# A hybrid decoder step in float32 on one core: block reads split over three queues, two weight loads moved in SP's order, normalisation rows and vectors fetched in steps

**Profile.** How to read it: one execution, slowest core, us unless ns; L and a number is a source line. 1 busy time by engine, 2 the same in 40 slices (tenths; PEclk the granted TensorE clock), 3 DMA queues, 4 the chain that set the end, 5 groups by cost and what they waited for, 6 DMA issues and landing times.

```text
span 1831.8 us, 35999 instructions
## 1 busy us (share of the span) xinstructions
PE 1724.0 (94%) x13797; PEld 1676.3 (92%) x13797; DVE 754.8 (41%) x1161; ACT 582.2 (32%) x830; POOL 197.9 (11%) x381
## 2 busy tenths in 40 slices
PE   5999989999999998999999978888899999979996
PEld 5999989999999998988999878888899999979996
DVE  3233223332222214454443556663453444445585
ACT  4333233332222213333333322343232333323431
POOL 0000000000000010000000057247300000010000
PEclk9999999999999978999999998999999999989998
DMA  9455555554444253222223545455623444586673
GB/s 270 137 152 149 162 155 150 149 149 144 137 137 124 65 166 95 67 80 64 66 78 104 162 109 151 121 142 136 165 75 94 127 137 139 148 265 167 175 221 110
DMA packets 352166, 249.39 MB, mean 136 GB/s; under 512 B 17101, under 2 KB 333971, under 8 KB 351026
## 3 DMA queue, kind: packets, MB, share of 16 engines
q1 hardware_dynamic: 335234, 207.38, 40.5%
q0 software_dynamic: 16848, 40.91, 7.2%
HBM read 230.03 MB, written 27.03 MB: 140 GB/s over the span
## 4 chain that ended last, share of the span: by engine, by line
PE 49%; DVE 4%; DMA 2%; SPq 2%; issue 2%; ACT 2%; DVEq 1%; POOLq 0%; POOL 0%; PEldq 0%; ACTq 0%; PEld 0%
PE bank L657 7%; PE bank L658 7%; PE bank L659 7%; PE bank L673 3%; PE bank L674 3%; PE bank L675 3%; PE bank L1062 3%; PE bank L1063 3%; PE bank L1064 3%; PE bank L851 2%; SPq L434 1%; DVE wl L645 1%; DMA wst<-in_w_out 1%; ACT wh L640 1%; PE bank L938 1%
## 5 line engine op out<-in xcount | busy, mean ns | idle before, releaser
L657 PE MATMUL bank<-xh,wh 128*128 128x260 f32 x1952 | 566.5, 290 | 0.3 <-issue 0.3
L658 PE MATMUL bank<-xl,wh 128*128 128x260 f32 x1952 | 556.0, 285 | 0.0
L659 PE MATMUL bank<-xh,wl 128*128 128x260 f32 x1952 | 555.5, 285 | 0.0
L645 DVE TENSOR_TENSOR wl<-wst,wh 128x2048 fp32r<-128x2048 f32 (+1 forms) x141 | 288.9, 2049 | 361.1 <-ACT wh L640 361.0
L657 PEld LDWEIGHTS bank<-xh,wh 128*128 128x128 f32 x1952 | 373.5, 191 | 0.9 <-issue 0.7
L658 PEld LDWEIGHTS bank<-xl,wh 128*128 128x128 f32 x1952 | 373.1, 191 | 0.0
L659 PEld LDWEIGHTS bank<-xh,wl 128*128 128x128 f32 x1952 | 372.6, 191 | 0.0
L640 ACT ACTIVATE wh<-wst 128x2048 fp32r<-128x2048 f32 (+1 forms) x141 | 243.0, 1723 | 138.7 <-PE bank L659 104.3
L1062 PE MATMUL bank<-xh,wh 128*128 128x264 f32 (+1 forms) x512 | 148.2, 289 | 11.7 <-DVE wl L645 11.7
L673 PE MATMUL bank<-xh,wh 128*128 128x260 f32 x512 | 155.7, 304 | 0.0
L674 PE MATMUL bank<-xl,wh 128*128 128x260 f32 x512 | 145.6, 284 | 0.0
(11 more groups left out here) (320 smaller groups left out, 2412.1 us busy)
## 6 DMA issues: line engine op xcount, KB each, us to landing
wst<-in_w_in SPq DMA_DIRECT2D x77, 1024.0 KB, 5.7
wst<-in_w_out SPq DMA_DIRECT2D x32, 1024.0 KB, 6.0
stage<-in_cache_cmp_k SPq DMA_DIRECT2D x128, 128.0 KB, 2.1
stage<-in_cache_cmp_v SPq DMA_DIRECT2D x128, 128.0 KB, 2.1
merge_gates<-sig POOLq DMA_DIRECT2D x32, 260.0 KB, 2.4
sig<-merge_gates POOLq DMA_DIRECT2D x32, 260.0 KB, 2.9
wst<-in_w_up_pool SPq DMA_DIRECT2D x16, 512.0 KB, 4.3
wst<-in_w_up_nsa SPq DMA_DIRECT2D x16, 512.0 KB, 4.2
```

The costliest lines, as they stand in the source:

```text
L645: dve.tensor_tensor(wl[:, b, 0:k], wst[:, b, 0:k], wh[:, b, 0:k].bitcast(F32), ALU.subtract).then_inc(w_lo[b], 1)
L657: pe.matmul(bank[:, 0:HALF], wh[:, b, k, :], hi[:, rows], start=(at == 0), stop=False)
L658: pe.matmul(bank[:, 0:HALF], wh[:, b, k, :], lo[:, rows], start=False, stop=False)
L659: last = pe.matmul(bank[:, 0:HALF], wl[:, b, k, :], hi[:, rows], start=False, stop=end)
```

**Old kernel.**

| | us |
|---|---|
| median of 3 runs | 1837.46 (1833.54 to 1839.86) |
| the profiled execution, its own time | 1833.37 |
| its span, first to last instruction | 1831.8 |
| PE busy in it | 1724.0 (94%) |
| mean granted clock of TensorE in it | 0.969 of full |
| moved by DMA | 249.39 MB |

**Task.**

```
h = x @ w_in + b_in               # x: 520 rows of 2048; w_in: 2048 x 9752
u, z_pool, q, kv, g_nsa, z_nsa, g_mrg = split(h)
A: trailing means of u over 2/4/8/16 rows, minus u; a linear map per group; times silu(z_pool); @ w_up_pool
B: per head sigmoid(g_nsa)-weighted sum of three attentions, times silu(z_nsa); @ w_up_nsa
     compressed: softmax(q kc) vc, kc/vc = silu(blocks of 32 cached rows @ w1) @ w2
     selected:   the 16 best blocks of 64 cached rows, ranked by the compressed scores
     window:     the last 512 cached rows
y = LayerNorm(ALPHA * x + (sigmoid(g_A) * A + sigmoid(g_B) * B) @ w_out) * ln_g + ln_b
```

**Patch.**

- **Barrier 1** is gone as a wait: PE, ACT, DVE and POOL still signal phase (later barriers count on it), and PE waits for xl instead.
- **Start.** SP asks for the second weight block after two slots of pages, ahead of the other two slots and w1. In the first key sequence ACT and DVE split it behind their four copies, not between the second and the third. DVE's first two sequences of each kind are written out ahead of the loop.
- **Keys to values.** SP asks for buffer 1's block ahead of the pages of value sequence 0 and of w1, not behind them.
- **Block reads.** SP and POOL read 6 of a head's 8 blocks, ACT the other two of both heads (load_rest), each from its own registers. The last block of the second key tile of a sequence is not read and not turned (its scores were not used before either). ACT starts at t = 6, once gather_ready is there, and then reads for tile t + 3 in tile t.
- **DVE.** rank_blocks moves from t = 0 to t = 1. The reciprocal is taken over 16 rows; the other 496 are multiplied by the constant 1/w in the instruction that subtracts.
- **POOL.** selw is built ahead of the block reads, the row numbers are 16 and come ahead of them too, and the pooling state is read two tiles later.
- **Normalisation.** gvec moves to the place of vc and is fetched in the first gate step. xs and two pieces of the upper rows are asked for at once, and the other pieces, bvec and the lower rows (now in four pieces) one by one as the units of buffer 0 are evacuated. DVE waits for each piece of the lower rows. Its last loop is written out.

```diff
@@ sync: start @@
             for slot in range(4):
                 load_pages(cache_cmp_k, slot * 4, slot, stage, page_in)
+                if slot == 1:
+                    load_unit(1, 0, gate_unit(1), first=True)
             sp.dma_start(w1[:, :, :], cmp_w1_k[0].rearrange("j d e -> d j e")).then_inc(w1_in, 16)
-            load_unit(1, 0, gate_unit(1), first=True)
@@ sync: keys to values @@
                     load_unit(0, 4, gate_unit(8))
+                    load_unit(1, 4, gate_unit(9))
                     load_sequence(cache, 0, 29)
                     sp.wait_ge(acc_ready, NB)
                     sp.dma_start(w1[:, :, :], cmp_w1_v[0].rearrange("j d e -> d j e")).then_inc(w1_in, 16)
-                    load_unit(1, 4, gate_unit(9))
@@ block reads @@
+        def load_chosen(eng, regs, cache, n, h, first, last, signal):
+            slot, base = n % 4, n // 2 * 32 + h * 16 + n % 2 * 8
+            eng.load(regs[0:last - first], row_offs.bitcast(I32)[:, base + first:base + last])
+            for r in range(first, last):
+                at = eng.snap(regs[r - first], min_val=0, max_val=2 * NPHYS - 1)
+                eng.dma_start(stage8[r % 2 * 64:r % 2 * 64 + 64, slot, r // 2, h * HD:(h + 1) * HD],
...
-                        load_chosen(cache_slc_k, f - W_END, f % 4)
+                        load_chosen(sp, block_regs, cache_slc_k, f - W_END, 0, 0, 6, k_in)
...
-                load_chosen(cache_slc_k, f - W_END, f % 4)
-                if f == W_END + 1:
+                load_chosen(pool, block_regs, cache_slc_k, f - W_END, 1, 0, 6, kp_in)
+                if f == W_END + 3:
                     pool.dma_start(snat, state_pool[0].rearrange("b j c -> (b j) c")).then_inc(pool_in, 16)
@@ scalar @@
+            def load_rest(cache, n, last=8):
+                for h in range(NKV):
+                    load_chosen(act, block_regs, cache, n, h, 6, last, k_in)
...
                 out_keys(t)
+                if t == 6:
+                    act.wait_ge(gather_ready, 1)
+                    load_rest(cache_slc_k, 0)
+                if 6 <= t < K_END - 3:
+                    load_rest(cache_slc_k, t + 3 - W_END, 8 - (t + 3) % 2)
...
                     values_hi(t + 1)
+                if VW_END <= t + 3 < V_END:
+                    load_rest(cache_slc_v, t + 3 - VW_END)
@@ scalar, first key sequence (vector likewise) @@
+                first = kv + par == 0 and isinstance(r, int) and r == 0
+                if not first:
+                    split_hi(act, 1 - par, fill + par, first=True)
                 out_pages(2)
                 out_pages(3)
+                if first:
+                    split_hi(act, 1, 0, first=True)
@@ barrier 1, on each of the four engines @@
-            barrier(pe, 1)
+            pe.sem_inc(phase, 1)
+            pe.wait_ge(x_lo, KD + 1)
@@ vector @@
-                        dve.tensor_scalar(invw, inv, float(w), None, ALU.min)
+                        dve.tensor_scalar(first_inv, first_rows, float(w), None, ALU.min)
...
-                    dve.tensor_tensor(src[:, 8:], src[:, 8:], invw, ALU.mult)
+                    dve.tensor_tensor(src[:, 8:24], src[:, 8:24], first_inv, ALU.mult)
+                    dve.scalar_tensor_tensor(rows[:, 16:], src[:, 24:], 1.0 / w, rows[:, 16:], ALU.mult, ALU.subtract)
                     dve.drain()
-                    dve.tensor_tensor(rows, src[:, 8:], rows, ALU.subtract)
+                    dve.tensor_tensor(rows[:, 0:16], src[:, 8:24], rows[:, 0:16], ALU.subtract)
...
-                if t == 0:
+                if t == 1:
                     rank_blocks()
@@ gpsimd: output projection @@
+            fetch_gates(0)
+            pool.wait_ge(yts, 8)
+            pool.dma_start(gvec[:, :], bass.AP(ln_g.tensor, ln_g.offset, [[0, P], [1, D]])).then_inc(ln_in, 16)
...
             pool.dma_start(xs[:, :], x_sample.rearrange("b s c -> (b s) c")).then_inc(xs_back, 16)
-            for c in range(4):
-                pool.dma_start(xn[:, 2:4, cols], x_rows[:, 2:4, cols]).then_inc(res_in[c], 16)
-            pool.dma_start(gvec[:, :], bass.AP(ln_g.tensor, ln_g.offset, [[0, P], [1, D]])).then_inc(ln_in, 16)
-            pool.dma_start(bvec[:, :], bass.AP(ln_b.tensor, ln_b.offset, [[0, P], [1, D]])).then_inc(ln_in, 16)
-            pool.dma_start(xn[:, 0:2, :], x_rows[:, 0:2, :]).then_inc(ln_in, 16)
+            fetch_rows(0, 0)
+            for i in range(0, 7):
+                pool.wait_ge(evac[0], 57 + i)
+                if i % 2 == 0 and i < 6:
+                    fetch_rows(0, i // 2 + 1)
+                if i == 5:
+                    pool.dma_start(bvec[:, :], bass.AP(ln_b.tensor, ln_b.offset, [[0, P], [1, D]])).then_inc(ln_in, 16)
+            fetch_rows(1, 0)
+            for c in range(1, 4):
+                pool.wait_ge(evac[0], 62 + 2 * c)
+                fetch_rows(1, c)
```

More of the change, by code:

```diff
@@ L260, in ended, with chosen_tile @@
             return range(parts_before(t) // 8 if t else 0, after // 8)
+        def chosen_tile(f):
+            return W_END <= f < K_END or f >= VW_END
         def landed(t):
[L264 removed]
+            return 16 * sum((8 if f < K_END and f % 2 else 10) if chosen_tile(f) else 1 for f in range(t % 4, t + 1, 4))
         def wait_tile(eng, t):
             eng.wait_ge(k_in[t % 4], landed(t))
[L269 to L271 removed]
+            if chosen_tile(t):
+                eng.wait_ge(kp_in[t % 4], 16 * 6 * sum(chosen_tile(f) for f in range(t % 4, t + 1, 4)))
+        def load_chosen(eng, regs, cache, n, h, first, last, signal):
[4 more added lines that the diff above has]
+                eng.dma_start(stage8[r % 2 * 64:r % 2 * 64 + 64, slot, r // 2, h * HD:(h + 1) * HD],
+                              blocks_of(cache)[bass.ds(at, 1), :, h, :].rearrange("o p d -> p (o d)")
+                              ).then_inc(signal[slot], 16)
         def blocks_of(cache):
@@ L425, in load_window @@
                              ).then_inc(k_in[slot], 16)
-            block_regs = [sp.alloc_register(f"block{r}") for r in range(8)]
-            def load_chosen(cache, n, slot):
-                sp.load(block_regs, row_offs.bitcast(I32)[:, n // 2 * 32 + n % 2 * 8:n // 2 * 32 + n % 2 * 8 + 8])
-                for r in range(8):
-                    at = sp.snap(block_regs[r], min_val=0, max_val=2 * NPHYS - 1)
-                    sp.dma_start(stage8[r % 2 * 64:r % 2 * 64 + 64, slot, r // 2, 0:HD],
-                                 blocks_of(cache)[bass.ds(at, 1), :, 0, :].rearrange("o p d -> p (o d)")
-                                 ).then_inc(k_in[slot], 16)
+            block_regs = [sp.alloc_register(f"block{r}") for r in range(6)]
             def load_filler(k):
@@ L547, in _ @@
             pool.drain().then_inc(const_ready, 1)
+            pool.wait_ge(step, C + 3)
+            pool.memset(selw, 1.0)
+            pool.drain()
+            for g, w in enumerate(POOL_W):
+                select(selw[:, g, :], ALU.is_ge, w - 16, [[-CTX, NB]], 1, 0.0)
+                select(selw[:, g, :], ALU.is_ge, CTX - 1, [[CTX, NB]], -1, 0.0)
+            pool.drain().then_inc(const_ready, 1)
             pool.wait_ge(step, C + 9)
@@ L550, in _ @@
                                pattern=[[1, NSEL], [-1, NSEL]], channel_multiplier=0).then_inc(tie_cut, 1)
-            block_regs = [pool.alloc_register(f"block{r}") for r in range(8)]
-            def load_chosen(cache, n, slot):
-                pool.load(block_regs, row_offs.bitcast(I32)[:, n // 2 * 32 + 16 + n % 2 * 8:n // 2 * 32 + 24 + n % 2 * 8])
-                for r in range(8):
-                    at = pool.snap(block_regs[r], min_val=0, max_val=2 * NPHYS - 1)
-                    pool.dma_start(stage8[r % 2 * 64:r % 2 * 64 + 64, slot, r // 2, HD:2 * HD],
-                                   blocks_of(cache)[bass.ds(at, 1), :, 1, :].rearrange("o p d -> p (o d)")
-                                   ).then_inc(kp_in[slot], 16)
+            block_regs = [pool.alloc_register(f"block{r}") for r in range(6)]
+            pool.wait_ge(step, C + 10)
+            pool.iota(first_rows.bitcast(I32), pattern=[[1, 16]], base=1, channel_multiplier=0)
+            pool.drain().then_inc(const_ready, 1)
             pool.wait_ge(gather_ready, 1)
@@ L1300, in _ @@
             act.wait_ge(o_out, 16)
+            block_regs = [act.alloc_register(f"block{r}") for r in range(2)]
+            def load_rest(cache, n, last=8):
+                for h in range(NKV):
+                    load_chosen(act, block_regs, cache, n, h, 6, last, k_in)
             def end_unit(k):
@@ L1436, in _ @@
             split_lo(dve, 0, 0)
-            barrier(dve, 1)
+            dve.sem_inc(phase, 1)
             def at(tensor, i):
@@ L1916, in high_step @@
                 if n == 0:
-                    dve.wait_ge(ln_in, 48)
                     spreads(2, 5)
@@ L1942, in _ @@
                     J = i * 2 + b - 1
+                    if J >= 16 and J % 4 == 0:
+                        dve.wait_ge(res_in[J // 4 - 4], 32)
```

(7 more changed lines are left out.)

81 lines of the change are left out of this document (41 added, 40 removed).

**After the run.** New time over old: 0.9614, so faster.

The changed kernel takes 1765.75 us (median of four runs, 1762.04 to 1766.46), against 1835.5 for the kernel before in the same set (four runs, 1832.97 to 1839.86): a ratio of 0.9614 with a 95% interval of 0.9589 to 0.9638. A second set gave 1763.95 (five runs) and 0.9609, 0.9590 to 0.9628. The forecast was 1765, range 1752 to 1785. The profiled execution took 1766.1 us with a span of 1764.6, so 67.2 us less than the span before, where the sum said 70.

The account below looks back on a forecast made before the run. PE, busy 1724.0 of 1831.8 us, bounds the kernel; only its idle and slow time can go. Waits 58.1 plus slow clock 13.4, less 1.5, take 70 off 1833.4: 1763.4, median forecast 1765, range 1752 to 1785.

Parts of the forecast that it names:

- Start: PE's 6.35 us wait for DVE's copy of slot 2 ends; gain 6.3, down to 4 if w1 is late.
- the sum: All gains added: waits 58.1 and slow clock 13.4, less 1.5 for small waits, 70 us off the profiled execution.
- Key tiles: Selected key tiles: khl waits give 12.8, tile 12's lateness 6.6, less 2 for ACT's reads; 17.4 us.
- the check on L938: Sign of being right: of PE's 17.7 us waiting for khl in the key tiles, some 4 to 5 remain.
- The ranking: Key tiles: moving rank_blocks behind DVE's khl of tile 1 removes PE's whole first khl wait, 3.3 us.
- The 4.3: Key tiles: PE's second khl wait, from DVE awaiting POOL's row numbers, then the 3.35 us reciprocal; all 4.3 go.
- Value tiles: SP's reads set 6.2 us a tile; shared out, PE's 5.2 sets the pace; gain 15, from 8 to 16.
- the sign against part 5: Value tiles' forecast is wrong if ACT's khl comes late without a DMA ending its wait, or ACT's reads exceed 0.8.
- the rule cited: Output projection: DMA engines change queues only at packet ends; later pieces and bvec each delay loads 1 to 3 us.
- All nine stretches of the sum: Half-clock stretches behind waits the change touches: PE busy 37.01 us in them, costing 18.5 us more than full speed.
- ACT becomes the bound: Rival, value tiles: ACT's reads wait 0.4 for SP's, 6.3 us a tile, 18 us more, 1783; chance 0.13.
- Slower than before: Rival, key and value tiles: ACT's reads cost some 1.6 us each and hold up its activations, 1850; chance 0.03.

Follow-up runs that it names:

- barrier_and_selw_back: The changed kernel with barrier 1 between all engines again and POOL building selw behind its reads of tile 11 again: 1770.72 us.
- whole_rows_back: The changed kernel with row numbers (behind tile 9's reads), minimum and reciprocal 512 wide again, and whole-row multiplication and subtraction: 1774.03 us.

**Why the prediction was right.**

The cures took the waits away much as the sum says, and most of the ledger is the sum's own terms. That the total is so near is in part luck: a cost that the sum does not have, 4.1 us for turning the odd key tiles, is half hidden by waits that gave a little more than forecast. PE's idle time fell by 53.8 us, where the sum has 53.0 (58.1 less the 5.1 of slow clock that is inside its value term) and takes off 1.5. PE's busy time fell by 13.4, where the sum has 18.5. The median hit to 0.75 us owes something to chance too: the changed kernel's own profiled execution took 1766.1, where the sum said 1763.4.

- **Barrier.** 0.9 (0.2 to 1.8) was forecast. Undoing it costs 1.2 us at the unit's first matmul and 0.3 to 1.6 behind the start, by how long the half clock lasts. This agrees with the range and does not test the 0.9.
- **Start.** The gain is right, 9.2 with barrier and clock against 9.8 (10.6 with the kernel's second profile). The reason was drawn too wide: the prediction took the new place of the block and the new order of the copies as one cure, and each is one by itself. That w1 comes in time was right: its matmuls (L738 before) wait for nothing.
- **Keys to values.** 7.4 us and 2.1 of slow clock forecast, 9.3 measured; undoing SP's order brings 7.3 back.
- **Key tiles.** Here the sum was 2.8 us too high. The step that failed is what the sum has at nothing: the prediction counts the block that is not turned as no work for PE, and PE's turning of the eight odd tiles takes 4.1 us more. The waits by themselves gave 18.9 (khl 10.7, the turning's waits 6.6 and 0.8, the first value tiles 0.8) against 17.4, and the slow clock 6.9 as forecast: 18.9 + 6.9 - 4.1 = 21.7 against 21.5 measured. The 10.7 for khl against 12.8 - 2 is two errors that cancel. "I take a loss of 2, from 0 to 4" for ACT's reads was too small, as they cost 3.5, in two places. I saw that at tile 7 and took the later reads to lie "beside what its activations need"; at tile 10 four reads stood ahead of a split. The other waits for khl, on the other hand, kept 3.4, where 4 to 5 was forecast, so the check on L938 fails (7.0) by ACT's part alone. The ranking (3.3) is exact. The 4.3 was right as a sum, but not by its cause as far as the runs show: with the reads taken from POOL and its fetch later, it stays away even with the wide reciprocal.
- **Value tiles.** 15.8 against 15, and 82.5 us against 83 to 86. SP's 6.2 to 6.3 a tile is shown. Two things came out wrong without harm. POOL's eight reads count 5.40, not 4.72, so POOL too was over PE's 5.2. And the sign against part 5, more than 0.8 for a read on ACT, did show: four took 3.0 to 3.8 us, 0.75 to 0.95 each, and up to 1.05 in the key tiles.
- **Output projection.** 13.6 with its clock against 12.9. L1062 is gone. The weight loads asked for beside the first pieces took 6.4 to 7.2 us against a median of 6.0, those beside bvec and the next pieces 5.9 to 6.1. So a piece held a load up by about a microsecond at most, where the estimate from the rule cited was 1 to 3. (One load took 8.4, at 1698.8, beside the last piece and the first stores of the output.)
- **Slow clock.** 18.5 us (13.4 + 5.1) forecast, 13.4 less of busy time measured. 4.1 of the difference is the turning of the odd tiles. 0.7 is the start, where 6.00 us of PE's work run at 0.50, against 4.59 before. All nine stretches of the sum are gone.

Of the rivals, "ACT becomes the bound" had its mechanism wrong: with ACT issuing too, 18 of SP's reads take 14.70 us in the changed kernel (0.82 each against 0.79), not 0.4 more. ACT becomes a bound by the number of its reads, and six are where it begins. "Slower than before" needed reads of 1.6 us; they took 0.7 to 1.05 (4.20 us for the four at 1051.83).

SP's timeline in the value tiles after, for that number:

```profile
1217.82 14.70 SPq L283 DMA_DIRECT2D stage<-in_cache_slc_v  x18
```

**What to carry to other kernels.**

When one issuing engine is over the pace of the bottleneck, price the others by their whole period, register loads and drains included, before giving them its work: the next one may be over it too. Work that is added to an engine with slack costs nothing only behind what the bottleneck waits for; ahead of a copy or a split it costs even when the engine is idle two thirds of the time. A piece of work left out can cost time when what is left has another shape: compare the time up to the next instruction, not the number of rows. Large fetches with long packets beside latency-bound loads with short ones are best spread out, one by one, in the slack of the loads.

**What was unexpected of the hardware.**

A drain on POOL behind DMAs that it has just issued is long. In the changed kernel, with none just issued, the first select follows the memset and its drain at once (POOL's timeline):

```profile
993.47 0.12 POOL L555 MEMSET kc<- 120x32 f32 x1 [10.94 <-issue]
993.73 2.56 POOL L499 TENSOR_SCALAR_AFFINE_SELECT kc<-kc 120x8 f32<-120x8 f32 x8
```

In barrier_and_selw_back, behind reads and the fetch of the pool state, the same pair is 5.98 us apart (1051.94 to 1057.92), and in whole_rows_back 2.96 us pass between the row numbers and the next reads, some 0.9 of them a register load. These gaps are most of what selw and the numbers cost POOL: the selects themselves are 2.9 us, the row numbers 0.57. That the drain waits for the DMAs' own work is the likely reading, but no run here changes only that.

Two 64 x 64 transposes in place of full ones made a set of eight take 1.31 us in place of 0.79, up to the next matmul, in every odd chosen tile.

The queues of two engines shared the DMA engines by packets, one for one (437 and 438), whatever their length, and 512-byte pieces of POOL's queue were put together into packets of some 4 KB, while those of SP's stayed at 512 bytes.
